# A pipeline of three spans for the mixing, a four-quarter triangular inverse, and predicated copies for its level blocks

### What is the reference?

```python
def rwkv7_mixer(p, mix, w0, w2, a0, a2, g2, k_k, k_a, r_k, ln_w, ln_b):
    """S_t = S_{t-1}(diag(w_t) - kk_t (a_t*kk_t)^T) + v_t k_t^T, y_t = S_t r_t."""
    ...
    def step(S, inp):
        r_t, w_t, k_t, v_t, kk_t, a_t = inp
        sa = jnp.einsum('bhvk,bhk->bhv', S, -kk_t)
        S = S * w_t[:, :, None, :] + sa[..., None] * (kk_t * a_t)[:, :, None, :] \
            + v_t[..., None] * k_t[:, :, None, :]
        return S, jnp.einsum('bhvk,bhk->bhv', S, r_t)
    ...
    _, y = lax.scan(step, S0, xs)

def reference(x, ...):
    h = rmsnorm(x, norm1_w[l])
    proj = h @ w_in[l]
    o_hg = hgrn2_mixer(...)
    o_rw = rwkv7_mixer(proj[..., HG_COLS:], ...)
    x = x + jnp.concatenate([o_hg, o_rw], axis=-1) @ w_out[l]
    h = rmsnorm(x, norm2_w[l])
    x = x + (jax.nn.silu(h @ ffn_w1[l]) * (h @ ffn_w3[l])) @ ffn_w2[l]
    return rmsnorm(x, final_norm_w)
```

### What does the change do?

The mixing becomes a pipeline of three spans: in iteration n tile n is in the recurrence, tile n + 1 is turned and goes through the levels 16 and 32, and tile n + 2 through the scores and the levels 2, 4 and 8. Projection runs one step further ahead, the buffers of the spans get second or third copies, the slots a new order (STEADY, and FULL for the own tiles), and the PSUM banks new uses: two for the early levels, two for the late levels and for turning, one for `r`, `u` and the state's sum together, and HK in the bank of the projection's small products. The heads of the second chunk (`half[1]`) lie with their two row halves swapped, so that the products of a level go round all four 64x64 quarters of the array (`ROWS[q]` in, `ROWS[q ^ g]` out); level 32's `z` writes the quarter of its own rows. `y` takes the whole matrix `at` in place of a masked block, and the copy of the product into `ts` is a predicated copy that takes only the level's block; GpSimd's masked blocks and VectorE's subtractions are gone, as are 12 small products per iteration that kept TensorE busy in the end (`WARMERS`).

```diff
-    LEAD = BT + 1
+    LEAD = BT + 2
...
-    WARMERS = {"y2": 12}
-    MIX_SLOTS = "turn r0 turn1 u0 sc0 n0 sc1 r1 y2 u1 z2 n1 y4 z4 y8 z8 y16 z16 y32 z32".split()
+    STEADY = "sc0 turn r0 turn1 sc1 u0 y16 n0 z16 y2 r1 z2 y32 y4 u1 z4 z32 y8 n1 z8".split()
+    FULL = "turn r0 turn1 u0 y16 sc0 n0 z16 r1 y32 u1 z32 h2 n1 g0 g1 g2 g3 g4 g5 g6 g7".split()
+
+    def mix_slots(n):
+        return FULL if n >= FIRST else STEADY
 
     def slots(n):
 
         ps = project_slots(n + LEAD)
-        count = len(MIX_SLOTS) if n + LEAD < STEPS else len(MIX_SLOTS) - 3
-        for i, name in enumerate(MIX_SLOTS):
+        names = mix_slots(n)
+        count = len(names) if n + LEAD < STEPS else len(names) - 3
+        for i, name in enumerate(names):
             yield name, ps[len(ps) * i // count:len(ps) * (i + 1) // count]
...
-        al = [sb(f"al{i}", [P, U, P]) for i in range(2)]
-        bk_ch, v_ch, hg_ch = sb("bk_ch", [P, U, 2, P]), sb("v_ch", [P, U, P]), sb("hg_ch", [P, U, 2, P])
+        al = [sb(f"al{i}", [P, U, P]) for i in range(3)]
-        sc = [sb(f"sc{i}", [P, 2, U, 64]) for i in range(2)]
-        pf = [sb(f"pf{i}", [P, H, 64]) for i in range(2)]
-        at = sb("at", [P, H, 64])
-        bl = [sb(f"bl{i}", [P, H, 64]) for i in range(2)]
-        pb = sb("pb", [P, H, 64])
-        ts, pst, ys = sb("ts", [P, H, 64]), sb("pst", [P, H, 64]), sb("ys", [P, H, 64])
+        sc = [sb(f"sc{i}", [P, 2, U, 64]) for i in range(3)]
+        at = [sb(f"at{i}", [P, H, 64]) for i in range(2)]
+        pb = [sb(f"pb{i}", [P, H, 64]) for i in range(3)]
+        ts = [sb(f"ts{i}", [P, H, 64]) for i in range(2)]
+        ys = [sb(f"ys{i}", [P, H, 64]) for i in range(2)]
+        unit = sb("unit", [P, H, 64])
+        lmt = sb("lmt", [P, 4, 64])
...
-        RU, NS, HK, RY, HO = 2, 3, 4, 5, 6
+        TURN, RU, RY, HO, HK = 2, 4, 5, 6, 7
         SMALL = bank[7]
-        ybank = [b8[g][:, 0:4] for g in range(2)]
-        zbank = [b8[g][:, 4:8] for g in range(2)]
+
+        def is_late(l):
+            return l >= 16
+
+        def ybank(l, g):
+            return b8[2 * is_late(l) + g][:, 0:4]
+
+        def zbank(l, g):
+            return b8[2 * is_late(l) + g][:, 4:8]
...
@@ -566,26 +594,32 @@
             def load_a(n):
 
                 sp.wait_ge(st_rw, (n // BT + 1) * UNITS * 48)
-                sp.wait_ge(APE.sem, APE.at(n - 1, "sc1"))
-                sp.wait_ge(BPE.sem, BPE.at(n - 2, "r1"))
+                sp.wait_ge(BPE.sem, BPE.at(n - 3, "r1"))
                 rw = S["rw"][n].rearrange("p (u k) t -> p u k t", k=6)
-                sp.dma_start(al[n % 2][:, :, :], rw[:, :, 0]).then_inc(ldA, 16)
-                sp.dma_start(bk_ch[ROWS[1], :, :, :], rw[ROWS[1], :, 2:4]).then_inc(ldA, 16)
+                sp.wait_ge(TPE.sem, TPE.at(n - 2, "bk1"))
+                sp.dma_start(al[n % 3][:, :, :], rw[:, :, 0]).then_inc(ldA[n % 2], 16)
...
+            def load_v(n):
+                sp.wait_ge(TPE.sem, TPE.at(n - 1, "v"))
+                rw = S["rw"][n].rearrange("p (u k) t -> p u k t", k=6)
+                sp.dma_start(v_ch[:, :, :], rw[:, :, 4]).then_inc(ldV, 16)
+                if is_own(n):
+                    if n > FIRST:
+                        sp.wait_ge(OAPE.sem, OAPE.at(o(n) - 1, "bonus"))
+                    sp.dma_start(rk_ch, rw[:, :, 5]).then_inc(ldK, 16)
...
-                last_of_block = (n + 2) % BT == 0
-                if name == ("z32" if last_of_block or n + 2 == FIRST else "r1") and n + 2 < NT:
-                    load_a(n + 2)
-                if name == "n1" and 0 <= n + 1 < NT:
+                coming = n + 3
+                if name == ("z8" if coming % BT == 0 or coming == FIRST else "n0") and coming < NT:
+                    load_a(coming)
+                if name == "y2" and 0 <= n + 2 < NT:
+                    load_v(n + 2)
+                if name == "u0" and 0 <= n + 1 < NT:
...
-            def A_scores(n, s, c):
+            def A_scores(n, c):
                 if c == 0:
-                    pe.wait_ge(AACT.sem, AACT.at(n, "bk0"))
-                    pe.wait_ge(ADVE.sem, ADVE.at(n, "bk1"))
+                    pe.wait_ge(ldA[n % 2], 64 * (n // 2 + 1))
                     if is_own(n):
-                        pe.wait_ge(OADVE.sem, OADVE.at(o(n), "bon"))
+                        pe.wait_ge(ldO[n % 2], 16)
+                    for g in range(2):
+                        pe.wait_ge(GDVE[g].sem, GDVE[g].at(n - 1, "T8"))
...
             def A_y(n, l):
-                i = LEVELS.index(l)
-                pe.wait_ge(APOOL.sem, APOOL.at(n, f"b{l}"))
+                if l == 16:
+                    pe.wait_ge(TDVE.sem, TDVE.at(n, "bk1"))
+                    pe.wait_ge(TACT.sem, TACT.at(n, "bk0"))
+                    if is_own(n):
+                        pe.wait_ge(OADVE.sem, OADVE.at(o(n), "bv"))
+                if l == 2:
+                    pe.wait_ge(ADVE.sem, ADVE.at(n, "t"))
+                else:
+                    for g in range(2):
+                        pe.wait_ge(inv_dve(g, l // 2).sem, inv_dve(g, l // 2).at(n, f"T{l // 2}"))
+                below, t = at[n % 2], ts[n % 2]
+                for u in range(U):
+                    for q in range(2):
+                        for g in range(2):
+                            last = mm(ybank(l, g)[ROWS[q ^ g], u], below[ROWS[q], g * U + u], t[ROWS[q], g * U + u])
+                            if u == U - 1 and q == 1:
+                                last.then_inc(inv_pe(g, l).sem, inv_pe(g, l).one(f"y{l}"))
+
+            def A_z(n, l):
                 for g in range(2):
-                    if i == 0:
+                    pe.wait_ge(inv_act(g, l).sem, inv_act(g, l).at(n, f"Y{l}"))
+                    if l == 2:
                         pe.wait_ge(ADVE.sem, ADVE.at(n, "t"))
                     else:
-                        pe.wait_ge(GDVE[g].sem, GDVE[g].at(n, f"T{LEVELS[i - 1]}"))
-                    for u in range(U):
-                        for r in ROWS:
-                            last = mm(ybank[g][r, u], bl[(i + 1) % 2][r, g * U + u], ts[r, g * U + u])
-                    last.then_inc(GPE[g].sem, GPE[g].one(f"y{l}"))
-
-            def A_z(n, l):
-                for g in range(2):
-                    pe.wait_ge(GACTS[g].sem, GACTS[g].at(n, f"Y{l}"))
-                    if l == 2:
-                        pe.wait_ge(ADVE.sem, ADVE.at(n, "Pi"))
-                        turned, other = pst, ys
-                    elif l == 32:
-                        pe.wait_ge(GDVE[g].sem, GDVE[g].at(n, "pst"))
-                        turned, other = ys, pst
-                    else:
-                        pe.wait_ge(GDVE[g].sem, GDVE[g].at(n, f"P{l // 2}"))
-                        turned, other = pb, ys
-                    for u in range(U):
-                        for r in ROWS:
-                            last = mm(zbank[g][r, u], turned[r, g * U + u], other[r, g * U + u])
-                    last.then_inc(GPE[g].sem, GPE[g].one(f"z{l}"))
+                        pe.wait_ge(inv_dve(g, l // 2).sem, inv_dve(g, l // 2).at(n, f"P{l // 2}"))
+                y, turned = ys[is_late(l)], unit if l == 2 else pb[n % 3]
+                for u in range(U):
+                    for q in range(2):
+                        for g in range(2):
+                            at_ = ROWS[q ^ g], g * U + u
+                            if l == 32:
+                                last = mm(zbank(l, g)[ROWS[q ^ g], u], y[at_], turned[at_])
+                            else:
+                                last = mm(zbank(l, g)[ROWS[q], u], turned[at_], y[at_])
+                            if u == U - 1 and q == 1:
+                                last.then_inc(inv_pe(g, l).sem, inv_pe(g, l).one(f"z{l}"))
...
                     pe.wait_ge(LDVE.sem, LDVE.at(b, "low"))
                     pe.wait_ge(RDVE.sem, RDVE.at(s - 1, "mx"))
                     pe.wait_ge(NSQ.sem, NSQ.at(b, "ln"))
+                    if s >= LEAD:
+                        pe.wait_ge(HDVES.sem, HDVES.at(s - LEAD, "c1"))
                     pe.matmul(SMALL[:, :], w2[0][:, p * P:(p + 1) * P], xw[:, :], start=True, stop=False)
                     pe.matmul(SMALL[:, :], w2[1][:, p * P:(p + 1) * P], xw[:, :], start=False, stop=True)\
...
             def mix_slot(n, name):
-                s, t_, m_ = n % 2, (n + 1) % 2, n + 1
-                ahead, now, full = m_ < NT, n >= 0, is_own(n)
-                if n + LEAD >= STEPS:
-                    keep_warm(WARMERS.get(name, 0))
...
             def T_(n, l, g):
-                dve.wait_ge(GPE[g].sem, GPE[g].at(n, f"z{l}"))
-                tt(ts[:, half[g]], ts[:, half[g]], zbank[g], ALU.subtract, GDVE[g], f"T{l}")
-                dve.wait_ge(GDVE[g].sem, GDVE[g].at(n, f"T{l}"))
+                dve.wait_ge(inv_pe(g, l).sem, inv_pe(g, l).at(n, f"z{l}"))
+                block_of_pairs = lmt[:, LEVELS.index(l)].bitcast(I32).unsqueeze(1).broadcast_to([P, U, 64])
```

(153 more changed lines are left out.)

208 lines of the change are left out of this document (94 added, 114 removed).

### What did one profiled run look like?

How to read it: one execution, slowest core, us unless ns; L and a number is a source line. 1 busy time by engine, 2 the same in 40 slices (tenths; PEclk the granted TensorE clock), 3 DMA queues, 4 the chain that set the end, 5 groups by cost and what they waited for, 6 DMA issues and landing times. The chain is left out here.

```text
span 1214.9 us, 29087 instructions; the slowest of 8 cores (1205.3 to 1214.9 us)
## 1 busy us (share of the span) xinstructions
PE 1093.3 (90%) x12200; PEld 877.8 (72%) x12200; DVE 772.7 (64%) x1075; ACT 594.6 (49%) x1058; POOL 290.8 (24%) x326
## 2 busy tenths in 40 slices
PE   0899778999989999998999999898689978999997
PEld 0687556777767777776777777788578867888885
DVE  3777866568597676857868577465544647444553
ACT  3566645555555655565555464444223435433342
POOL 6132312135322233432224134111131210000000
PEclk9999979999999999999999999899988988999999
DMA  6455545434434542524434432463441247555420
GB/s 139 122 147 147 139 122 159 121 89 114 114 100 133 144 123 68 152 71 105 122 88 129 125 97 80 110 181 86 105 139 37 74 150 231 208 208 185 166 100 35
DMA packets 222321, 150.81 MB, mean 124 GB/s; under 512 B 29040, under 2 KB 212848, under 8 KB 222192
## 3 DMA queue, kind: packets, MB, share of 16 engines
q1 hardware_dynamic: 222192, 148.95, 42.8%
HBM read 120.48 MB, written 28.44 MB: 123 GB/s over the span
## 5 line engine op out<-in xcount | busy, mean ns | idle before, releaser
L73 PE MATMUL r_bank<-rows_hi,r_w_hi 128*128 128x512 f32 (+2 forms) x648 | 271.2, 419 | 22.7 <-ACT rows_hi L63 12.0
L74 PE MATMUL r_bank<-rows_lo,r_w_hi 128*128 128x512 f32 (+2 forms) x648 | 246.1, 380 | 0.0
L75 PE MATMUL r_bank<-rows_hi,r_w_lo 128*128 128x512 f32 (+2 forms) x648 | 245.7, 379 | 0.0
L68 DVE TENSOR_TENSOR r_w_lo<-rows_raw,r_w_hi 128x1024 fp32r<-128x1024 f32 x81 | 117.4, 1450 | 80.7 <-ACT r_w_hi L63 80.2
L73 PEld LDWEIGHTS r_bank<-rows_hi,r_w_hi 128*128 128x128 f32 x648 | 124.3, 192 | 57.8 <-issue 30.2
L1706 POOL TENSOR_TENSOR r_bl<-r_at,lm 128x512 f32<-128x512 f32 x80 | 121.9, 1524 | 126.8 <-ACT r_at L972 65.5
L75 PEld LDWEIGHTS r_bank<-rows_hi,r_w_lo 128*128 128x128 f32 x648 | 124.2, 192 | 23.9
L74 PEld LDWEIGHTS r_bank<-rows_lo,r_w_hi 128*128 128x128 f32 x648 | 124.7, 193 | 20.8 <-issue 4.5
L632 PEld LDWEIGHTS r_bank<-r_ts,r_bl 64*64 64x64 f32 x2560 | 84.0, 134 | 38.7 <-issue 22.7
L632 PE MATMUL r_bank<-r_ts,r_bl 64*64 64x64 f32 x2560 | 98.1, 222 | 12.3 <-DVE r_ts L1302 4.5
L972 ACT ACTIVATE r_ys<-r_bank 128x256 f32<-128x256 f32 x160 | 58.5, 382 | 83.6 <-PE r_bank L632 81.0
(11 more groups left out here) (277 smaller groups left out, 2108.7 us busy)
## 6 DMA issues: line engine op xcount, KB each, us to landing
rows_raw<-in_w_in_dram SPq DMA_DIRECT2D x81, 512.0 KB, 5.1
f_up_raw<-in_ffn_w_dram SPq DMA_DIRECT2D x22, 1024.0 KB, 7.5
channels<-in_x_t_dram SPq DMA_DIRECT2D x16, 512.0 KB, 8.7
s_rw<-r_out_bk SPq DMA_DIRECT2D x16, 512.0 KB, 4.0
r_hg_ch<-s_hg SPq DMA_DIRECT2D x16, 512.0 KB, 5.7
rows_raw<-in_ffn_w_dram SPq DMA_DIRECT2D x6, 1024.0 KB, 9.8
f_dn_raw<-in_ffn_w_dram SPq DMA_DIRECT2D x5, 1024.0 KB, 10.7
s_rw<-r_out_v SPq DMA_DIRECT2D x16, 256.0 KB, 2.5
```

The costliest lines, as they stand in the source:

```text
L68: return eng.tensor_tensor(lo, raw, hi.bitcast(F32), ALU.subtract)
L73: eng.matmul(out, lhs[0], rhs[0], start=first, stop=False)
L74: eng.matmul(out, lhs[0], rhs[1], start=False, stop=False)
L75: return eng.matmul(out, lhs[1], rhs[0], start=False, stop=last)
```

### How long did it take before?

| what | value |
|---|---|
| time before, median (lowest to highest) of 3 | 1221.55 us (1219.15 to 1243.1) |
| profiled execution: time; span of its slowest core | 1216.72 us; 1214.9 us |
| TensorE matmul (PE) busy | 1093.3 us (90%) |
| weight load (PEld) busy | 877.8 us (72%) |
| VectorE (DVE) busy | 772.7 us (64%) |
| ScalarE (ACT) busy | 594.6 us (49%) |
| GpSimd (POOL) busy | 290.8 us (24%) |

### Did it help?

Run time went down by 1.3%.

The changed kernel took 1205.29 us (median of 4; before, 1226.79): ratio 0.9873, 95% interval 0.9839 to 0.9907. It is faster by 1.3%, which counts as within 2%, where 5.7% was forecast. Measured again beside the experiments it took 1185.66 us against 1219.1: 0.9749, interval 0.9718 to 0.9781. Either kernel has slow executions, in which some cores run at a lower granted clock; the ratios leave them out, so they are not the quotients of the medians. In the first measurement some pairs of cores had a lower mean granted clock in every execution, and in the profiled one the difference lies in the feed-forward part; in that of the repeated measurement no core has it there. Stages of the changed kernel are therefore read from the repeated measurement.

The account below looks back on a forecast made before the run. The prediction took TensorE to bound the kernel from the second block on, with idle time behind the last projection. Its terms, 40 + 10 + 20 = 70 us, gave about 1151 us; it predicted 1152 us, range 1110 to 1200.

Parts of the forecast that it names:

- 40 us of TensorE time in the inverse: Shared iterations: inverse products on all four quarters save 3.6 us a tile, some 40 us over 12 iterations.
- 10 us of work moved out of the shared stretch: Shared stretch: the longer lead moves one recurrence step (6 us) and one late inverse (4 us) out of it.
- 20 us in the end: End, about 220 us in five iterations before: six shorter ones expected to take 200 us, 20 us less.
- the likeliest sum: Whole kernel: 40 + 10 + 20 = 70 us less, about 1151 us; faster by over 2% given 0.84.
- the way to a slower kernel: Shared banks and next scores: in-order TensorE waits 5 us in each of 17 iterations, 85 us, ending at 1236; slower 0.05.
- 3.6 was forecast: Inverse, per tile: nine of ten half levels fall from about 1.2 to 0.8 us, 9 x 0.4 = 3.6 us.
- 50 us forecast: Shared stretch: 40 us from the inverse on four quarters plus 10 us of work moved out.
- a late inverse: Shared stretch: the longer lead moves one late inverse, 4 us, out of it.
- the recurrence 6.3 where 6 was: Shared stretch: the longer lead moves one recurrence step, 6 us, out of it.
- the idle quarter of 840 to 880 us: Behind the last projection: the chain of one tile's inverse was said to leave TensorE idle a quarter of the time.
- The iterations without such projections: End: six shorter iterations for five, with two inverses and the recurrence filling each other's waits; 200 us in all.
- the rival: The strongest way to a slower kernel: TensorE waiting 5 us, mostly on VectorE, in 17 iterations, 85 us; slower 0.05.

### Why was the prediction wrong?

The forecast was 1152 us, 70 us off the time: 40 us of TensorE time in the inverse, 10 us of work moved out of the shared stretch (where projection and mixing run together), and 20 us in the end, the stretch from the last projection step to the feed-forward part. The measured change was 1.3% at first, to 1205.29 us, above the range of 1110 to 1200. Measured again it was 2.5%, 33 us, to 1185.66 us, inside the range but not by the terms of the sum. Summed from the starts of TensorE's instructions (us, means of the cores; changed kernel measured again; the last column of each stretch has the scores moved one slot later, on the six cores without a lower clock):

| TensorE | shared: before | changed | moved | end: before | changed | moved |
|---|---|---|---|---|---|---|
| inverse's products | 123.5 | 70.8 | 70.8 | 58.1 | 37.3 | 37.0 |
| recurrence's products | 51.2 | 44.9 | 45.4 | 25.7 | 32.3 | 32.8 |
| warming products | 0 | 0 | 0 | 14.1 | 0 | 0 |
| idle | 53.5 | 70.4 | 55.5 | 37.0 | 62.8 | 60.5 |
| all else | 504.9 | 508.5 | 500.4 | 113.8 | 121.4 | 117.7 |
| sum | 733.1 | 694.6 | 672.1 | 248.7 | 253.8 | 248.0 |

The work fell by more than the forecast had; the waits are what it had wrong. TensorE's idle time grew by 16.9 us in the shared stretch and by 25.8 us in the end, where the likeliest sum put no new wait in the one and fewer waits in the other.

**The main cause of the small gain: a new wait in the first slot of each iteration.** The scores of the next tile stand right behind the last product of the early levels of the tile before and share its banks, so they must wait until VectorE has copied that product out. Each engine takes its slots in order, so what VectorE has ahead of that copy it finishes first. One such place, VectorE and TensorE of core 3 in the changed kernel (start, duration, and in brackets the idle time before and what ended it):

```profile
441.14 0.41 DVE L1346 TENSOR_TENSOR r_nst<-r_nst,r_bank 128x256 f32<-128x256 f32 x1
441.59 0.42 DVE L1346 TENSOR_TENSOR r_nst<-r_nst,r_keep_L 128x256 f32<-128x256 f32 x1
441.93 0.68 DVE L1429 TENSOR_TENSOR r_out_kt<-r_out_kt,r_t_qq 128x512 f32<-128x512 f32 x1
442.53 0.76 DVE L1361 COPY_PREDICATED r_ts<-r_lmt,r_bank 128x256 f32<-128x256 int32 x2
```

And TensorE, whose scores begin when the second copy is done:

```profile
443.44 0.69 PE L666 MATMUL r_bank<-r_al,r_bk_ch 64*64 64x64 f32 x32 [1.19 <-DVE r_ts L1361]
```

VectorE is busy without a gap; the copies come fourth, and TensorE stands for 1.19 us. At block boundaries the wait put down to this copy reaches 5.4 us. With the scores moved behind the turning products, one slot later on every engine and nothing else changed, the kernel took 1157.53 us, 28 us less than the changed kernel's 1185.66. By the table 14.9 us of that are idle time of the shared stretch and 8 us other work there, mostly the scores and the turning products, which take less in the new order. So the step of the prediction that failed first is this wait: it was named, and priced at 5 us an iteration, but only as the way to a slower kernel, and the likeliest sum had it at nothing.

**The inverse on four quarters: right, and larger than forecast.** Its ten half levels (two products for each of five levels) fell from 11.5 to 6.6 us an iteration, 4.9 us where 3.6 was forecast, 38 to 22 ns an instruction. With the products ordered chunk by chunk the inverse took 9.1 us and the iteration 45.5 us, against 44.1 and 47.8 before: the undisturbed iteration is the inverse's time over a rest of 36.4 us, plus the wait above where it shows (1.2 us). The Trainium skill, "TensorEngine Tiling (Array Packing)", section Key Properties, says that different tiles can load weights and multiply in parallel; by these rates, the trace agrees.

**The shared stretch together: 50 us forecast, 38 us measured** (the last projection step's small product at 694.6 us, 733.1 before). The inverse gave 52.7 us there, where 40 and a further 4 for a late inverse were forecast, the recurrence 6.3 where 6 was: that the stretch came this near to its forecast, with 16.9 us of new idle time, is luck. With the scores one slot later the step comes at 672.1 us, 61 us earlier than before the change.

**The end: 20 us shorter forecast, 5 us longer measured** (248.7 to 253.8 us). The forecast took the idle quarter of 840 to 880 us for the chain of one tile's inverse, in whose waits the spans would put work. The kernel before says otherwise: 8.1 of the 9.4 us idle there on core 0 are one wait for a load.

```profile
PE r_bank L642 <- DMA r_t_e<-s_rw: 8.1, 1, 8.1
```

TensorE works 20.7 us less in the end, 14.1 of them the warming products that are gone, but it is idle for 25.8 us more. Part of that is in the first of the two iterations that project the own tokens. They take 52 to 56 us each, as before (49 to 58); in the first one the loads of weights stand in one DMA queue behind a load that waits 13.9 us for the recurrence, 18 us from one load of weights to the next. With that load issued five slots later this iteration took 45 to 51 us, the end 246.5 us and the kernel 1176.01 us, 9.7 us less. The lost warming products are not the reason: put back, they made the end 19 us longer, 18.2 of them their own time, and the granted clock was no higher (0.87 to 0.89 over the cores from 740 to 930 us, 0.86 to 0.92 without them). It had been 0.91 to 0.95 before the change; what the fall costs was not measured. The iterations without such projections did get shorter, as forecast (23 to 27 us in place of 34, and on core 0 58 us in place of 69 for the last two together), but six stand where five stood. With the load later the end is still 18 us over the forecast; two waits for other loads, 8.0 and 7.0 us (`r_t_k` and `r_hg_ch`, means of the cores), stand in it, and whether they can be had back was not tested.

The 28 and 9.7 us of the two moves add up to about the 37 us that the repeated measurement is short of the forecast. They were not run together, and the larger gain of the inverse is in the balance too, so the sum is no proof that nothing else is missing.

**The feed-forward part: no change forecast, 23 us more on half of the cores in the first profiled execution.** The granted clock there was 0.81 on cores 0, 1, 4 and 5, between its two levels of 1.2 and 2.4 GHz, and 1.00 on the others, with TensorE busy without a break on both kinds; 251 us against 228. Measured again, all cores stood at 0.99 or 1.00, and the ratio fell from 0.9873 to 0.9749, some 15 us. The Trainium skill, "TensorE: Matmul & The Clock Gate", section Seeing it yourself, has a peak-current limit that takes a whole die to 13/16 of the clock once three of its cores run dense matmuls. The number agrees with the 0.81; the extent does not: cores 2 and 3 of the same die ran the same work at 1.00. What sets it off in one execution and not in another was not found.

### What carries over to other kernels?

When a chain is cut into spans that are woven together, look at each seam: what the first slot of an iteration must see done, on which engine, and how much in-order work that engine has ahead of it. One slot of distance was worth 28 us here, nearly as much as the change itself (33 us). A wait that is plausible enough to be named as the rival belongs into the likeliest sum too. Before idle time is counted as a gain, read what ended it: 8.1 of 9.4 us were a load here, not the chain that the change shortens. And a load that waits holds up the loads behind it in its queue: 13.9 us of such a wait, and 9.7 us of the kernel's time.

### What did the runs show of the hardware?

64x64 products in float32 that go round all four quarters took 22 ns an instruction, on two quarters 38 ns, and 30.5 ns when two pairs of quarters followed each other in blocks of 16 instructions: nearly half of the gain comes with the hand-over alone, which I had not expected. The granted clock of 0.81 struck two pairs of cores in one execution, one pair on each die, while the other pair of the same die ran the same work at 1.00; in the profiled execution of the repeated measurement no core had it.
